# Own rows first, halo rows second, in the last four units of the down projections of layer 0

### What is the reference?

```python
def reference(x, ...):
    h = x
    for layer in range(DEPTH):                      # DEPTH = 2
        if layer == N_A_LAYERS:                     # N_A_LAYERS = 1
            k_band, v_band = shared_kv(h, kv_norm, w_kv, cos, sin)
        hn = rms_norm(h, norm_mix_pre[layer])
        if layer < N_A_LAYERS:
            mix = gmlp_mixer(hn, ...)               # (1024 x 4096), gate, (2048 x 1024)
        else:
            mix = swa_sink_mixer(hn, k_band, v_band, w_q, ...)
        h = h + rms_norm(mix, norm_mix_post[layer])
        ff = swiglu(rms_norm(h, norm_ffn_pre[layer]), w_gate_up, w_down)   # 1024 x 5632, 2816 x 1024
        h = h + rms_norm(ff, norm_ffn_post[layer])
    return h
```

### Which lines change?

For `n = 1` and `n = 2`, the last four units run all own passes first and then all halo passes, with the transposes of the own rows ahead of the last halo unit. `unit_done` is now raised by the halo pass. The queues of ScalarE, VectorE and GpSimd handle the own rows' norm first, then two weight units, then the halo's norm with the other two units in between. The gate/up stage begins with the own passes of its first two slabs, the halo transposes inside the second, and then the halo passes of both. The stage after the feed-forward part computes K/V of the own rows, then the first slab of queries, and then K/V of the halo rows. The diff, cut to its core:

```diff
@@ -484,10 +485,10 @@
                 if s + 1 < N_V:
                     layer_norm(s + 1)
             for n in (1, 2):
+                y_stat(n, "o")
+                h_stat(n, "o")
                 y_stat(n, "h")
                 h_stat(n, "h")
-                y_stat(n, "o")
-                h_stat(n, "o")
             y_stat(3, "o")
             h_stat(3, "o")
             y_stat(4, "o")
...
@@ -528,7 +529,9 @@
                     if e == 0:
                         midway()
                     pe.wait_ge(w_lo, u + e + 1)
-                    own_pass(x, 0, WL, u + e, tiles, BANK, last=KT - 1).then_inc(unit_done, 1)
+                    mm = own_pass(x, 0, WL, u + e, tiles, BANK, last=KT - 1)
+                    if releases:
+                        mm.then_inc(unit_done, 1)
             def slab_halo(j, u, es=range(2)):
                 for e in es:
...
@@ -536,7 +539,7 @@
                     pe.wait_ge(w_hi, u + e + 1)
                     halo_pass(WH, u + e, tiles, BANK, first=0)
                     pe.wait_ge(w_lo, u + e + 1)
-                    halo_pass(WL, u + e, tiles, BANK, last=KT - 1)
+                    halo_pass(WL, u + e, tiles, BANK, last=KT - 1).then_inc(unit_done, 1)
             def slab(j, u, midway=lambda: None, es=range(2)):
                 for e in es:
...
@@ -617,19 +620,22 @@
                     mm = nc.tensor.matmul(ps[0:HALO, MIX + 1, c], ws_hh[:, g, :], v_halo[:, w], start=True, stop=True)
                 mm.then_inc(mixed, 1)
-            def down_own(n, u, slots, x, last_k, midway=lambda: None):
+            def down_own(n, u, slots, x, last_k, ends=False):
                 tiles = [(i, k, ps[:, ACC[n][0] + o, :]) for i, (k, o) in enumerate(slots)]
                 pe.wait_ge(w_hi, u + 1)
                 own_pass(x, 0, WH, u, tiles, BANK, first=0)
                 own_pass(x, 1, WH, u, tiles, BANK)
-                midway()
                 pe.wait_ge(w_lo, u + 1)
                 for tile in tiles:
                     mm = own_pass(x, 0, WL, u, [tile], BANK, last=last_k)
-                    if tile[1] == last_k and tile[0] < UK - 1:
+                    if ends:
+                        if tile[1] == last_k:
+                            mm.then_inc(acc_own, 1)
+                    elif tile[1] == last_k and tile[0] < UK - 1:
                         mm.then_inc(acc_first, 1)
-                mm.then_inc(unit_done, 1)
+                if not ends:
+                    mm.then_inc(unit_done, 1)
             def down_halo(n, u, slots, last_k):
                 tiles = [(i, k, ps[:, ACC[n][1] + o, :], HS) for i, (k, o) in enumerate(slots)]
...
@@ -684,11 +690,11 @@
             def ends(n, units, last_k):
                 for u, slots in units:
-                    mm = down_halo(n, u, slots, last_k)
-                mm.then_inc(acc_halo, 1)
+                    down_own(n, u, slots, HS, last_k, ends=True)
                 for e, (u, slots) in enumerate(units):
-                    down_own(n, u, slots, HS, last_k,
-                             (lambda: norm_transposes(n, "h")) if e == len(units) - 1 else lambda: None)
+                    if e == len(units) - 1:
+                        norm_transposes(n, "o")
+                    down_halo(n, u, slots, last_k).then_inc(unit_done, 1)
             pe.wait_ge(hs_lo, N_U)
             ends(1, [(U_OUT + i, down_slots(i)) for i in range(n_out - ENDS, n_out)], last_k)
...
@@ -712,13 +718,11 @@
                     ends(n, [(base + i, ffn_down_slots(i)) for i in range(N_DOWN - ENDS, N_DOWN)], HT - 1)
+            slab_own(S_G0, U_G0, norm=(1, "o"), releases=False)
+            slab_own(S_G0 + 1, U_G0 + 2, releases=False, midway=lambda: norm_transposes(1, "h"))
             x_there(1, "h")
             slab_halo(S_G0, U_G0)
-            slab_halo(S_G0 + 1, U_G0 + 2, [0])
-            norm_transposes(1, "o")
-            slab_own(S_G0, U_G0, norm=(1, "o"))
-            slab_halo(S_G0 + 1, U_G0 + 2, [1])
-            slab_own(S_G0 + 1, U_G0 + 2)
+            slab_halo(S_G0 + 1, U_G0 + 2)
             for c in range(2, N_G):
                 bank_free(S_G0 + c)
                 slab(S_G0 + c, U_G0 + 2 * c, (lambda: hidden_transposes(H_F[0])) if c == 2 else lambda: None)
...
@@ -727,23 +731,22 @@
             ffn_down(2, 0, U_D0, True)
-            x_there(2, "h")
             pe.wait_ge(w_lo, U_KV + 1)
-            halo = [(k, k, ps[:, 2 + S_KV % 2, 0:2 * P], XS) for k in range(KT)]
-            halo_pass(WH, U_KV, halo, 2 * P, first=0)
-            halo_pass(WL, U_KV, halo, 2 * P, last=KT - 1)
-            norm_transposes(2, "o")
             for q in range(2):
                 own = [(k, k, ps[:, S_KV % 2, 0:2 * P]) for k in range(q * KT // 2, (q + 1) * KT // 2)]
                 x_there(2, "o", q, x_hi)
                 own_pass(XS, 0, WH, U_KV, own, 2 * P, first=0)
                 own_pass(XS, 0, WL, U_KV, own, 2 * P)
                 x_there(2, "o", q)
-                mm = own_pass(XS, 1, WH, U_KV, own, 2 * P, last=KT - 1)
+                own_pass(XS, 1, WH, U_KV, own, 2 * P, last=KT - 1)
                 if q == 0:
                     norm_transposes(2, "q")
-            mm.then_inc(unit_done, 1)
-            slab_own(S_Q, U_Q, XQ, norm=(2, "q"))
+            slab_own(S_Q, U_Q, XQ, norm=(2, "q"), releases=False)
+            norm_transposes(2, "h")
+            x_there(2, "h")
+            halo = [(k, k, ps[:, 2 + S_KV % 2, 0:2 * P], XS) for k in range(KT)]
+            halo_pass(WH, U_KV, halo, 2 * P, first=0)
+            halo_pass(WL, U_KV, halo, 2 * P, last=KT - 1).then_inc(unit_done, 3)
             pe.wait_ge(k_rot, 4)
             nc.tensor.transpose(ps[:, TR + 1, 0:HALO], krot_halo[:, :], ident[0:HALO, 0:HALO])
...
@@ -864,15 +867,17 @@
             def square_own(n, e):
                 o = own_halves(n)[e]
-                if e == 0 and n in (2, 4):
-                    act.wait_ge(acc_first, n // 2)
+                if n in (1, 2):
+                    act.wait_ge(acc_own, 2 * n - 1 + e)
+                elif e == 0 and n == 4:
+                    act.wait_ge(acc_first, 1)
                 else:
                     act.wait_ge(unit_done, LAST_UNIT[n] + e)
                 nc.scalar.activation(xn_own[:, half_of(o)], ps[:, ACC[n][0] + o, :], ACT.Square, accum_out=y_ssq["o"][:, e:e + 1]).then_inc(y_sq, 1)
             def shift_y(n):
-                act.wait_ge(acc_halo, n)
+                act.wait_ge(unit_done, LAST_UNIT[n] + 1)
                 b = ACC[n][1]
                 nc.scalar.activation(halves(t_halo[:, :]), ps[HALO:P, b:b + 2, :], ACT.Copy).then_inc(y_shifted, 1)
...
@@ -926,19 +931,22 @@
             def norm(n):
                 u = LAST_UNIT[n] + 1 - ENDS + NW
+                square_own(n, 0)
+                square_own(n, 1)
+                square_h(n, "o")
+                hi(u)
+                for q in range(2):
+                    xt_hi(n, "o", q)
+                if n == 2:
+                    xt_hi(n, "q", 0)
+                    xt_hi(n, "q", 1)
+                hi(u + 1)
                 shift_y(n)
                 square_halo(n)
-                hi(u)
+                hi(u + 2)
                 square_h(n, "h")
-                hi(u + 1)
+                hi(u + 3)
                 xt_hi(n, "h", 0)
-                square_own(n, 0)
-                square_own(n, 1)
-                hi(u + 2)
-                square_h(n, "o")
-                for q in range(2):
-                    xt_hi(n, "o", q)
-                hi(u + 3)
             norm(1)
...
@@ -1197,25 +1203,38 @@
             def norm(n):
                 u = LAST_UNIT[n] + 1 - ENDS + NW
+                gain_own(n, 0)
+                gain_own(n, 1)
+                residual(n, "o")
+                normed(n, "o")
+                if n == 2:
+                    xq(0)
+                for q in range(2):
+                    xt_lo(n, "o", q)
+                if n == 2:
+                    xq(1)
+                lo(u)
+                if n == 2:
+                    xt_lo(n, "q", 0)
+                    xt_lo(n, "q", 1)
+                lo(u + 1)
                 add_halo(n)
                 gain_halo(n)
                 residual(n, "h")
-                lo(u)
+                lo(u + 2)
                 normed(n, "h")
                 if n == 1:
-                    lo(u + 1)
-                xt_lo(n, "h", 0)
-                gain_own(n, 0)
-                gain_own(n, 1)
-                residual(n, "o")
-                if n == 1:
-                    lo(u + 2)
-                normed(n, "o")
-                xt_lo(n, "o", 0)
+                    xt_lo(n, "h", 0)
+                lo(u + 3)
+                if n == 2:
+                    xt_lo(n, "h", 0)
+
+            def xq(q):
+                c = half_of(q)
+                nc.vector.scalar_tensor_tensor(out=t_own[:, c], in0=h_own[:, c], scalar=h_rstd["o"][:, 0:1], in1=g_q[:, c],
+                                               op0=ALU.mult, op1=ALU.mult).then_inc(xq_ready, 1)
```

(35 more changed lines are left out.)

### What does the profiler show before the change?

One profiled execution on the slowest core, in us unless ns is written; L12 is line 12 of the kernel. 1 busy time (PEld: TensorE's weight loads), 2 busy tenths in 40 slices (PEclk: granted clock), 3 DMA queues, 4 the chain that ended last, 5 costly groups with the idle time before them and its releaser, 6 DMA issues.

```text
span 524.3 us, 5376 instructions; the slowest of 8 cores (502.5 to 524.3 us)
## 1 busy us (share of the span) xinstructions
PE 497.1 (95%) x2102; PEld 392.0 (75%) x2102; DVE 343.1 (65%) x349; ACT 273.5 (52%) x306; POOL 69.0 (13%) x67
## 2 busy tenths in 40 slices
PE   5989979999999999999999999969899899999995
PEld 5868766676678777878787788757767788888884
DVE  2665669655244876766665555569975798777762
ACT  4563465534133575644645534565674776666640
POOL 4022238584001400000000000210000100000000
PEclk9888878888688899999999999989889988888887
DMA  8997796876442558956556566317956199999901
GB/s 254 245 298 219 235 274 242 223 209 200 161 160 81 164 202 245 350 207 234 202 201 217 194 231 240 90 71 227 322 173 241 29 350 330 347 342 349 341 34 41
DMA packets 21385, 115.07 MB, mean 219 GB/s; under 512 B 4784, under 2 KB 4912, under 8 KB 8816
## 3 DMA queue, kind: packets, MB, share of 16 engines
q1 hardware_dynamic: 21360, 114.73, 66.4%
HBM read 114.19 MB, written 0.52 MB: 219 GB/s over the span
## 4 chain that ended last, share of the span: by engine, by line
PE 73%; DVE 8%; DMA 6%; ACT 4%; SPq 4%; POOL 2%; issue 2%; DVEq 0%; POOLq 0%; ACTq 0%
PE ps L501 45%; PE ps L508 17%; DMA raw<-weights 5%; DVE WL L1047 2%; PE ps L602 2%; ACT WH L843 2%; PE ps L604 2%; PE ps L587 1%; DMA h_own<-x_own 1%; PE ps L616 1%; SPq L370 1%; PE ps L615 1%; PE ps L617 1%; PE ps L781 1%; ACT xn_own L858 1%
## 5 line engine op out<-in xcount | busy, mean ns | idle before, releaser
L1047 DVE TENSOR_TENSOR WL<-raw,WH 128x2048 fp32r<-128x2048 f32 x98 | 223.3, 2288 | 95.1 <-ACT WH L843 95.1
L843 ACT ACTIVATE WH<-raw 128x2048 fp32r<-128x2048 f32 x98 | 187.3, 1913 | 110.1 <-PE ps L501 77.6
L501 PE MATMUL ps<-WH,XS 128*128 128x512 f32 (+1 forms) x496 | 135.5, 418 | 0.2
L501 PEld LDWEIGHTS ps<-WH,XS 128*128 128x128 f32 x496 | 101.7, 210 | 20.7 <-issue 0.9
L501 PE MATMUL ps<-WL,XS 128*128 128x512 f32 (+1 forms) x248 | 71.3, 413 | 0.0
L501 PE MATMUL ps<-WH,HS 128*128 128x512 f32 x240 | 65.1, 418 | 0.0
L501 PEld LDWEIGHTS ps<-WL,XS 128*128 128x128 f32 x248 | 50.8, 207 | 10.0
L501 PEld LDWEIGHTS ps<-WH,HS 128*128 128x128 f32 x240 | 49.6, 207 | 9.9
L508 PE MATMUL ps<-WH,XS 128*128 128x512 f32 (+1 forms) x160 | 47.0, 419 | 5.7 <-DVE v_halo L1112 5.0
L508 PE MATMUL ps<-WL,XS 128*128 128x512 f32 (+1 forms) x160 | 44.6, 403 | 0.0
L508 PEld LDWEIGHTS ps<-WH,XS 128*128 128x128 f32 x160 | 30.8, 203 | 14.9 <-DVE v_halo L1112 5.9
(11 more groups left out here) (163 smaller groups left out, 466.3 us busy)
## 6 DMA issues: line engine op xcount, KB each, us to landing
raw<-weights SPq DMA_DIRECT2D x98, 1024.0 KB, 7.6
g_pre<-gains SPq DMA_DIRECT2D x4, 512.0 KB, 7.0
bias<-b_in SPq DMA_DIRECT2D x8, 256.0 KB, 14.9
ln<-ln_gb SPq DMA_DIRECT2D x8, 256.0 KB, 10.5
g_post<-gains SPq DMA_DIRECT2D x4, 512.0 KB, 10.2
raw<-weights SPq DMA_DIRECT2D x2, 512.0 KB, 9.0
h_own<-x_own SPq DMA_DIRECT2D x1, 512.0 KB, 6.3
g_q<-gains SPq DMA_DIRECT2D x1, 512.0 KB, 10.3
```

The source lines that it names most:

```text
L501: mm = nc.tensor.matmul(dst, own_part(x, k, part), w[u % NW][:, slot * width:(slot + 1) * width], start=k == first, stop=k == last)
L843: nc.scalar.activation(WH[i % NW][:, :], raw[r][:, :], ACT.Copy).then_inc(w_hi, 1)
L1047: nc.vector.tensor_tensor(WL[i % NW][:, :], raw[raw_use(i)[0]][:, :], f(WH[i % NW][:, :]), ALU.subtract).then_inc(w_lo, 1)
```

### How long did it take before?

| what | before |
|---|---|
| time, median of 3 runs | 510.28 us (509.94 to 510.33) |
| profiled execution, span of the slowest core (core 4) | 524.3 us |
| span of core 0, same execution | 505.5 us, granted clock 0.965 |
| TensorE busy, of the span of core 4 | 497.1 us (95%) |
| VectorE, ScalarE busy | 343.1 us (65%), 273.5 us (52%) |
| core 0, waits of TensorE, 150 to 193 us (n = 1) | 1.0 + 0.8 + 0.7 us |
| core 0, waits of TensorE, 319 to 356 us (n = 2) | 3.4 + 0.8 + 0.3 us |

### Faster or slower?

Slower: a run takes 3.5% more time than it did.

| what | before | after |
|---|---|---|
| time, median of 4 runs | 510.11 us (509.21 to 510.33) | 527.71 us (527.43 to 531.49) |
| ratio, 95% interval | | 1.0351 (1.0322 to 1.0379) |
| span of core 0 in the profiled execution | 505.5 us | 522.9 us, granted clock 0.948 |
| core 0, n = 1: first matmul of the last four units to the third gate/up slab | 150.66 to 192.76: 42.1 us | 148.57 to 195.27: 46.7 us |
| core 0, n = 2: first matmul of the last four units to the second query slab | 317.79 to 356.23: 38.4 us | 320.43 to 371.23: 50.8 us |

The account below looks back on a forecast made before the run. TensorE was taken to bound both transitions, waiting for normalised, transposed inputs or converted weight units. Terms +4 and +11, perhaps 1 for the clock, under 1 given back, summed to +15: 525 us, range 518 to 531.

Parts of the forecast that it names:

- The wait for the own rows at the second transition goes: After the feed-forward part: TensorE's 3.42 us idle for the own rows shrinks to about 0.5, covered by three halo units.
- The halo add begins 13.2 us after the own passes, the halo is normalised near 22.8: VectorE's queue: the halo add waits for two subtractions ending near 13.2 us; its chain then needs 9.7 us.
- First transition +4, second +11: Net loss in us forecast after the mixer's output projection (first) and after the feed-forward part (second).
- About 8 and 15 us of idle time: TensorE's new waiting forecast at the first and second transitions, replacing 2.5 to 4 and 4.5 us.
- the third unit's rounding: First transition, ScalarE: it stands behind the halo's square, ready near 17.5 us but wanted at 14.5, so TensorE idles 3.0.
- the fourth subtraction: First transition, VectorE: TensorE waits 1.0 us for the fourth weight unit's subtraction.
- the second query unit's subtraction: Second transition, VectorE: the queries wait 1.5 us for the subtraction of their second weight unit.
- The clock: perhaps 1 us: TensorE: repeated gaps of 3 us bring a lower granted clock, adding perhaps 1 us.
- Sooner maxima of the scores give back under 1: Score maxima that come sooner win back less than 1 us.
- The rounding behind the halo's square makes TensorE wait: ScalarE's queue: the third unit's rounding stands behind the halo's square, counted as 3.0 us idle in the first transition.

### Why was the prediction right, and where its terms were off?

The main cause, as the traces and runs show it: with the halo passes last, the halo's norm chain starts only after them, and in the queues of VectorE and ScalarE it alternates with the conversion of the next weight units. TensorE, which used to run own passes over that chain, waits for it. The waits of TensorE on core 0 grew from 2.5 to 6.0 us in the first transition and from 4.5 to 12.6 us in the second, and the kernel went from 510.11 to 527.71 us (ratio 1.0351). The waits cost twice, as more matmuls ran at the lower clock with them: TensorE was busy for 477.4 us instead of 469.3 with the same matmuls. With the halo's elementwise steps cut to an eighth of their columns, the ratio to the kernel before on the same chip fell to 1.0117, and the first transition took 42.4 us on every core, nearly the 42.1 of the kernel before; with eight subtractions of the low parts cut to a sixteenth it fell to 1.0120. The two cuts overlap, as they shorten one chain, and can't be added. The second also shortens the kernel before: in the two transitions together, as means over cores, it won 9.7 us in the changed kernel and 3.7 in the kernel before, so about 6 us are the subtractions' new place.

The forecast was 525 us, 15 over the kernel before. Its mechanism held; the sizes of two terms did not, and they erred in opposite directions.

- *The wait for the own rows at the second transition goes.* Right: 3.42 us became 0.4, and the first transition's 0.7 became 0.3.
- *The halo add begins 13.2 us after the own passes, the halo is normalised near 22.8.* Right for the first transition: 172.37 and 182.01 us on core 0, 12.9 and 22.6 us after the own passes ended at 159.45. In the second, where the query input's copies stand ahead too, it was 20.3 and 29.9 us.
- *First transition +4, second +11.* Near: with the change made after the mixer alone, the kernel took 515.05 us, 5.0 over the kernel before, and 12.7 remain for the second; core 0 showed 4.6 and 12.4. The forecast's +4 is too low by its own figures: 8 us of waiting for the 2.5 that it had counted before is +5.5, and only a 4 that it does not derive makes it +4. In waits alone core 0 showed +3.5 and +8.1; the rest of each step is slower matmuls.
- *About 8 and 15 us of idle time.* Too much: 6.0 and 12.6 us were measured. In the first, the third unit's rounding was waited for 2.4 us and not 3.0, and the fourth subtraction (forecast 1.0) was not waited for: the matmuls ahead of it ran at the lower clock and covered it. In the second, the second query unit's subtraction (forecast 1.5) was covered in the same way.
- *The clock: perhaps 1 us.* This is the term that was mis-sized. With dummy transposes in the gaps 5.8 us came back (ratio 1.0237), though 1.6 of that may be chance; eight 128 x 512 matmuls behind the gaps of the second transition took 3.78 us in the change and 2.14 with the gaps filled. By TensorE's busy time on core 0 it is 8.1 us. The granted clock in core 0's second transition was 0.86, against 0.96 in the kernel before, and 0.50 from 365 to 380 us. Too much idle time (23 us for 18.6) and too little for the clock nearly cancelled; that 525 was forecast and 527.7 measured is in this part luck.
- *Sooner maxima of the scores give back under 1.* Somewhat more: in the kernel before, TensorE waited 0.89 us for the rotated queries and 0.62 and 0.28 for the probabilities; after, only the 0.28 is left, 1.5 us given back.
- *The rounding behind the halo's square makes TensorE wait.* True as a wait, wrong as a price of its own. With that rounding moved ahead of the square, the time did not change (ratio 1.0349): the wait of 2.4 us joined that of 3.3 behind it to one of 6.0.

The Trainium skill, "SBUF — State Buffer", section "Who interferes with whom", says that a VectorE instruction with two SBUF inputs contends with a GpSimd instruction that reads SBUF. The traces agree: the halo's mean of squares on GpSimd took 0.98 us beside a subtraction, and 0.18 us where the subtraction had been cut. It costs under 1 us in the halo's chain, and it was 0.98 us in the kernel before as well, so it is no part of the loss.

What stays open: how the remaining loss in the second transition divides between the K/V unit's subtraction, the low parts behind the last subtraction and the bare key rotation; none of the three was taken away alone, and the rotation's 2.7 us was there in every kernel that had the new order after the feed-forward part and no dummies in the gap. A version with the halo's add ahead of the two subtractions was not tried, nor was the short halo chain in the kernel before.

### What carries over to other kernels?

Reordering the matmuls doesn't shorten a norm chain, it only chooses which chain is covered: count, for each chain, from its last input to its first consumer, with everything that stands ahead of it in the queues of the elementwise engines. Here a wait of 3.4 us was traded for waits on a chain that takes 12 us from the halo's add to its low parts. A wait that a reordering removes can be the front part of a longer one, so follow it to the wait behind before giving it a price. Where gaps of 2 to 3 us follow one another, price the lower clock behind them too. Dummy matmuls in the gaps show a part of it; TensorE's busy time, before and after, gives another estimate.

### What did the runs show of the hardware?

- Gaps of 2 to 3 us, one after another, brought TensorE to the lower clock. Within 24 us on core 0 it had gaps of 2.4, 1.1, 2.9, 0.7 and 2.1 us, and the granted clock was then 0.50 (1.2 GHz of 2.4) from 365 to 380 us. A sixth gap, of 2.7 us, fell into that stretch, and the engine was busy for 8.6 of its last 10 us. In the kernel before, one gap of 3.4 us was followed by 0.50 from 344 to 346, 0.64 to 348 and 1.00 from there.
- The slow matmuls began at once behind a gap or only some time later, and this differed between cores of one execution. Behind the same gap of 2.4 us, the first four matmuls took 1.22 us on cores 0 and 7; on core 2 they took 0.74, and four of the same shape 3.3 us later took 1.20. Core 0's line comes first, then those of core 2:

```profile
342.95 1.22 PE L502 MATMUL ps<-WH,XS 128*128 128x256 f32 x4 [2.44 <-DVE WL L1053]
```

```profile
341.87 0.74 PE L502 MATMUL ps<-WH,XS 128*128 128x256 f32 x4 [2.43 <-DVE WL L1053]
...
345.12 1.20 PE L502 MATMUL ps<-WH,XS 128*128 128x256 f32 x4
```

The Trainium skill, "TensorE: Matmul & The Clock Gate", section "What's actually happening", gives the array two clocks, 1.2 GHz when idle and 2.4 GHz when busy; the durations here, 3.78 and 2.14 us for the same eight matmuls, agree with it: on core 0 the eight that took 3.78 us ran while the granted clock was 0.50.

- The same kernel before took 510.1 us on one chip and 520.0 to 520.6 on the chip of two later runs, where in every execution some of its cores had a granted clock below 0.94. Only ratios to the kernel before on the same chip, and stretches of single cores, were compared between them.
